# First weight chunk in halves ahead of the caches, and root factors of the inner norms multiplied in behind the projections

## The edit

- At the start the first chunk of `w_in_even` is loaded and split in two halves, with a signal for each. The third chunk moves ahead of the constants. GpSimd queues the convolution cache only when the first chunk has landed, and the cache pages when the third has.
- At both inner norms the rows are no longer normed before the projection. ScalarE makes `HH` of x times the gain, VectorE `HL`, and the projection starts on them; the sum of squares is made in two halves, one ahead of the first projection and one behind it.
- The root factor (one number for each token) is multiplied in behind the projection: in the FFN by VectorE to gate and up on their way out of PSUM; in the retention layer to the cosines and sines, to v as it is copied out, and to the gate tiles g.
- `s_cv`, `s_crt`, `s_cn` and `s_sel` are merged into other semaphores, and a block of the constants moves.

```diff
@@ sync (loads)
-            load_in(q, w_in_even[0], starts[0])
+            half = DK // 2
+            for i, done in enumerate((s_first, s_ring[0])):
+                sp.dma_start(as_in(chunk(q))[:, i * half:(i + 1) * half, :],
+                             icols(w_in_even[0], starts[0])[:, i * half:(i + 1) * half, :]).then_inc(done, 16)
             load_in(q + 1, w_in_even[0], starts[1])
+            load_in(q + 2, w_in_even[0], starts[2])
             sp.dma_start(C[:, P + 1:NCONST], const[:, P + 1:NCONST]).then_inc(s_const, 16)
-            for c0 in starts[2:]:
-                load_in(q + 2, w_in_even[0], c0)
+            for c0 in starts[3:]:
+                load_in(q + 3, w_in_even[0], c0)
                 q += 1
@@ gpsimd
+            nc.gpsimd.memset(U[:, :, 0:W - 1], 0.0).then_inc(s_zero, 1)
+            pool.wait_ge(s_ring[0], 16)
             for b in range(2):
                 pool.dma_start(CC[0:120, b, :], cache_conv[0, 4 * b:4 * b + 4].rearrange("b w c -> (b w) c"))\
                     .then_inc(s_cc, 16)
-            nc.gpsimd.memset(U[:, :, 0:W - 1], 0.0).then_inc(s_zero, 1)
+            pool.wait_ge(s_ring[2], 16)
@@ tensor
-            def sumsq(r):
-                for k in range(DK):
+            def sumsq(r, half):
+                for k in range(4 * half, 4 * half + 4):
...
 def project_first
                 for k in range(DK):
                     pe.wait_ge(s_hl, DK * r + k + 1)
                     for i, out in enumerate(outs):
+                        if k == 0:
+                            pe.wait_ge(s_xt, DK * r + 5 + i)
...
-            arrived(C_EVEN)
+            pe.wait_ge(s_first_lo, 1)
             wh, wl = (as_in(x) for x in parts(C_EVEN))
             for k in range(DK):
+                if k == DK // 2:
+                    arrived(C_EVEN)
...
-            sumsq(1)
+            sumsq(1, 0)
             project_first(C_FFN, (PB[0][:, 0:T], PB[1][:, 0:T]), s_gu, 1)
+            sumsq(1, 1)
             for c in range(FF // IC):
+                if c == 1:
+                    pe.wait_ge(s_rt, NT + 1)
                 if c >= 2:
-                    pe.wait_ge(s_hid, 2 * (c - 1))
+                    pe.wait_ge(s_gr, 4 * (c - 1))
...
-            sumsq(2)
+            sumsq(2, 0)
             project_first(C_ODD, (PB[0][:, 0:T], PB[1][:, 0:T]), s_rq, 2)
+            sumsq(2, 1)
...
 def scores(h)
                 if h < 2:
-                    pe.wait_ge(s_gs, h + 3)
+                    pe.wait_ge(s_gr, 2 * FT + h + 3)
@@ scalar, norm_act(r, q)
                 func(RS[:, 0, 0:1], eps, ACT.Sqrt).then_inc(s_ach, 1)
-                for i in range(4):
+                g = param_(("g1", "g2")[r - 1])
+
+                def squares(i):
                     act.wait_ge(s_xt, DK * r + 2 * i + 2)
-                    if i == 0:
-                        act.wait_ge(s_down, DOWN[r - 1][3] + 1)
                     func(SQ[:, 2 * i:2 * i + 2, :], XT[:, 2 * i:2 * i + 2, :], ACT.Square).then_inc(s_sq, 1)
+
+                squares(0)
+                squares(1)
+                if r == 1:
+                    act.wait_ge(s_down, DOWN[0][3] + 4)
+                for k in range(DK):
+                    act.wait_ge(s_xt, DK * r + k + 1)
+                    func(HH[:, k, :], XT[:, k, :], ACT.Copy, scale=g[:, k:k + 1]).then_inc(s_hh, 1)
+                squares(2)
+                squares(3)
+                prepare(q)
                 act.wait_ge(s_ms, r)
                 act.wait_ge(s_ach, 4 + r)
                 func(RS[:, 0, :], PB[4][:, 0:T], ACT.Sqrt, bias=eps).then_inc(s_rt, 1)
-                for k in range(DK):
-                    act.wait_ge(s_ht, NT + DK * (r - 1) + k + 1)
-                    func(HH[:, k, :], HT[:, k, :], ACT.Copy).then_inc(s_hh, 1)
-                prepare(q)
@@ scalar, start
-            prepare(0)
+            act.wait_ge(s_first, 16)
+            func(WH[:, 0, 0:CW // 2], chunk(0)[:, 0:CW // 2], ACT.Copy).then_inc(s_first_hi, 1)
+            act.wait_ge(s_ring[0], 16)
+            func(WH[:, 0, CW // 2:CW], chunk(0)[:, CW // 2:CW], ACT.Copy).then_inc(s_hi, 1)
@@ scalar, FFN and gates
-                    func(GA[:, j, :], PB[4 * (c % 2) + j][:, 0:T], ACT.Silu).then_inc(s_silu, 1)
+                    func(GA[:, j, :], GA[:, j, :], ACT.Silu).then_inc(s_silu, 1)
...
-                func(gate_tile(n), gate_bank(n), ACT.Silu).then_inc(s_gs, 1)
+                func(gate_tile(n), gate_tile(n), ACT.Silu).then_inc(s_gs, 1)
...
-                for i, n in enumerate(gates_in(h)):
-                    if i == 1 and h >= 1:
-                        gated_high(h - 1)
+                for n in gates_in(h - 1)[1:] if h >= 1 else ():
                     gate(n)
-                if h >= 5:
+                if h >= 1:
                     gated_high(h - 1)
+                for n in gates_in(h)[0:1]:
+                    gate(n)
@@ vector
-            def norm_dve(r, gain, q):
-                dve.wait_ge(s_rt, NT + r)
-                link(V.reciprocal(RS[:, 1, :], RS[:, 0, :]))
-                g = param_(gain)
-                for k in range(DK + 1):
-                    if k < DK:
-                        V.scalar_tensor_tensor(out=HT[:, k, :], in0=XT[:, k, :], scalar=g[:, k:k + 1],
-                                               in1=RS[:, 1, :], op0=ALU.mult, op1=ALU.mult).then_inc(s_ht, 1)
-                    if k >= 1:
-                        dve.wait_ge(s_hh, DK * r + k)
-                        V.tensor_tensor(HL[:, k - 1, :], HT[:, k - 1, :], full(HH[:, k - 1, :]), ALU.subtract)\
-                            .then_inc(s_hl, 1)
-                prepare(q)
+            def rows_low(r, k):
+                g = param_(("g1", "g2")[r - 1])
+                dve.wait_ge(s_hh, DK * r + k + 1)
+                V.scalar_tensor_tensor(out=HL[:, k, :], in0=XT[:, k, :], scalar=g[:, k:k + 1],
+                                       in1=full(HH[:, k, :]), op0=ALU.mult, op1=ALU.subtract).then_inc(s_hl, 1)
...
 def add_down(d)
+                    if d == 1 and half == 1:
+                        for k in range(4):
+                            rows_low(2, k)
                     dve.wait_ge(s_down, before + n * (half + 1))
                     for j in range(4):
                         x = XT[:, 4 * half + j, :]
                         V.tensor_tensor(x, x, PB[down_bank(d, half) + j][:, 0:T], ALU.add).then_inc(s_xt, 1)
+                        if d == 0 and half == 1:
+                            rows_low(1, j)
+                if d < 2:
+                    for k in range(4, DK):
+                        rows_low(d + 1, k)
...
-            norm_dve(1, "g1", C_FFN + 2)
+            prepare(C_FFN + 2)
+            dve.wait_ge(s_rt, NT + 1)
+            link(V.reciprocal(RS[:, 1, :], RS[:, 0, :]))
             for c in range(FF // IC):
+                for j in range(2):
+                    dve.wait_ge(s_gu, 4 * c + j + 1)
+                    V.tensor_tensor(GA[:, j, :], PB[4 * (c % 2) + j][:, 0:T], RS[:, 1, :], ALU.mult).then_inc(s_gr, 1)
                 prepare(C_FFN + 2 * c + 3)
                 for j in range(2):
+                    dve.wait_ge(s_gu, 4 * c + 2 + j + 1)
+                    if c >= 1:
+                        dve.wait_ge(s_hdl, 2 * c + j - 1)
+                    V.tensor_tensor(HF[:, j, :], PB[4 * (c % 2) + 2 + j][:, 0:T], RS[:, 1, :], ALU.mult)\
+                        .then_inc(s_gr, 1)
+                for j in range(2):
                     i = 2 * c + j
...
-                    V.tensor_tensor(HF[:, j, :], GA[:, j, :], PB[4 * (c % 2) + 2 + j][:, 0:T], ALU.mult)\
-                        .then_inc(s_hid, 1)
+                    V.tensor_tensor(HF[:, j, :], GA[:, j, :], HF[:, j, :], ALU.mult).then_inc(s_hid, 1)
...
+            dve.wait_ge(s_rt, NT + 2)
+            link(V.reciprocal(RN, RS[:, 0, :]))
+            factor = RN.rearrange("p (o n) -> p o n", o=1).to_broadcast([P, 2, T])
+            V.tensor_tensor(cos, cos, factor, ALU.mult)
+            link(V.tensor_tensor(sin, sin, factor, ALU.mult))
+
+            def scaled_gate(n):
+                dve.wait_ge(s_g, n + 1)
...
+                V.tensor_tensor(gate_tile(n), gate_bank(n), RN, ALU.mult).then_inc(s_gr, 1)
...
                 if c < H:
                     prepare(C_ODD + 8 + c + 3)
+                else:
+                    scaled_gate(2 * (c - H))
+                    scaled_gate(2 * (c - H) + 1)
             prepare(C_ODD + 19)
...
 loop over heads h
                 if h + 1 < H:
                     decayed_scores(h + 1)
+                for n in gates_in(h - 1)[1:] if h >= 1 else ():
+                    scaled_gate(n)
...
                 if h < H - 3:
                     prepare(C_ODD + 20 + h)
+                for n in gates_in(h)[0:1]:
+                    scaled_gate(n)
```

(110 more changed lines are left out.)

## What the kernel has to compute

```python
def rmsnorm(x, g):
    y = x * lax.rsqrt(jnp.mean(x * x, axis=-1, keepdims=True) + EPS)
    return y * g

# layer 0 (even)
a, gate, q, k, v = split(rmsnorm(x, norm_mix_even) @ w_in_even)     # first products of the kernel
u = a * sigmoid(gate)            # causal depthwise conv, layer norm, swish
                                 # q, k normed by head, stick-breaking attention with paged k/v caches
x += concat(conv, attention) @ w_out_even
h = rmsnorm(x, norm_ffn_even)                                       # inner norm 1
x += (silu(h @ w_gate) * (h @ w_up)) @ w_down

# layer 1 (odd)
q, k, v, g = split(rmsnorm(x, norm_mix_odd) @ w_in_odd)             # inner norm 2
q, k = rotary(q), rotary(k) * RET_DK ** -0.5
o = group_norm(retention(q, k, v, state))
x += (silu(g) * o) @ w_out_odd
x += top2_of_8_experts_swiglu(rmsnorm(x, norm_ffn_odd))             # mixture of experts (MoE)
```

## Baseline

| | |
|---|---|
| time, median of 3 runs | 1731.29 us (1729.17 to 1732.43) |
| time of the profiled execution | 1735.9 us |
| its span in the profile | 1734.2 us |
| TensorE (PE) busy | 1656.5 us (96%) |
| VectorE (DVE) busy | 1292.8 us (75%) |
| ScalarE (ACT) busy | 1056.6 us (61%) |
| GpSimd (POOL) busy | 82.1 us (5%) |
| granted TensorE clock, mean | 0.971 of full speed |
| DMA | 492.18 MB, mean 284 GB/s |
| chain that ended last | PE 89%, DVE 4%, ACT 4%, issue 1%, DMA 1% |

### Its profile

The page is one execution under the profiler, slowest core; times in us unless marked ns, Lnnn a source line. Parts: engine busy times, 40 slices in busy tenths (PEclk is TensorE's granted clock), DMA queues, the critical chain, the costliest instruction groups (busy, mean ns, idle before and its releaser), DMA issues.

```text
span 1734.2 us, 24151 instructions
## 1 busy us (share of the span) xinstructions
PE 1656.5 (96%) x9216; PEld 1413.3 (81%) x9216; DVE 1292.8 (75%) x1102; ACT 1056.6 (61%) x926; POOL 82.1 (5%) x95
## 2 busy tenths in 40 slices
PE   4999999999999999599999999999999999999998
PEld 3967989999898889478878878788788788788785
DVE  4777264544976476568888888888888888888888
ACT  4534244433354474367777777876877877777774
POOL 2024000000001000100000000000000000000200
PEclk9989699999999999889999999999999999999999
DMA  7534159855569325569999999999999999999993
GB/s 249 190 101 125 35 177 355 272 183 171 183 206 325 125 92 180 210 251 377 344 380 380 359 378 373 351 391 363 353 394 362 359 391 356 366 384 350 375 394 146
DMA packets 237509, 492.18 MB, mean 284 GB/s; under 512 B 8749, under 2 KB 66353, under 8 KB 237184
## 3 DMA queue, kind: packets, MB, share of 16 engines
q1 hardware_dynamic: 227944, 457.08, 73.4%
q0 software_dynamic: 9504, 34.24, 5.9%
HBM read 463.82 MB, written 27.95 MB: 284 GB/s over the span
## 4 chain that ended last, share of the span: by engine, by line
PE 89%; DVE 4%; ACT 4%; issue 1%; DMA 1%; POOL 0%; ACTq 0%; SPq 0%; DVEq 0%
PE bank L665 26%; PE bank L666 26%; PE bank L667 26%; PE bank L932 1%; PE bank L1195 1%; PE bank L807 1%; DMA ring<-in_w_in_even 1%; DVE WL L1656 1%; ACT WH L1552 1%; PE bank L849 1%; ACT L1552 1%; PE bank L1164 1%; PE bank L983 0%; PE bank L1099 0%; ACT moe_YE L1613 0%
## 5 line engine op out<-in xcount | busy, mean ns | idle before, releaser
L1656 DVE TENSOR_TENSOR WL<-moe_MORE,WH 128x2048 fp32r<-128x2048 f32 x192 | 439.3, 2291 | 88.3 <-ACT WH L1552 86.6
L1552 ACT ACTIVATE WH<-moe_MORE 128x2048 fp32r<-128x2048 f32 x192 | 367.5, 1917 | 155.3 <-PE bank L667 155.2
L1656 DVE TENSOR_TENSOR WL<-ring,WH 128x2048 fp32r<-128x2048 f32 x144 | 329.2, 2291 | 59.7 <-ACT WH L1552 59.7
L665 PE MATMUL bank<-WH,moe_XEH 128*128 128x512 f32 x896 | 361.0, 403 | 3.1 <-DVE moe_XEL L2029 2.2
L667 PE MATMUL bank<-WH,moe_XEL 128*128 128x512 f32 x896 | 355.2, 396 | 0.0
L666 PE MATMUL bank<-WL,moe_XEH 128*128 128x512 f32 x896 | 355.1, 396 | 0.0
L1552 ACT ACTIVATE WH<-ring 128x2048 fp32r<-128x2048 f32 x144 | 275.8, 1918 | 90.1 <-PE bank L667 90.1
L665 PE MATMUL bank<-HH,WH 128*128 128x264 f32 x960 | 281.0, 293 | 9.8 <-DVE HL L1648 7.9
L666 PE MATMUL bank<-HL,WH 128*128 128x264 f32 x960 | 277.0, 289 | 0.0
L667 PE MATMUL bank<-HH,WL 128*128 128x264 f32 x960 | 276.6, 288 | 0.0
L1633 DVE TENSOR_TENSOR WL<-ring,WH 128x2048 fp32r<-128x2048 f32 x80 | 181.1, 2263 | 128.1 <-ACT WH L1251 128.1
(11 more groups left out here) (337 smaller groups left out, 1812.3 us busy)
## 6 DMA issues: line engine op xcount, KB each, us to landing
moe_MORE<-in_moe_w_gate SPq DMA_DIRECT2D x72, 1024.0 KB, 6.0
moe_MORE<-in_moe_w_up SPq DMA_DIRECT2D x72, 1024.0 KB, 6.7
ring<-in_moe_w_down SPq DMA_DIRECT2D x64, 1024.0 KB, 6.6
moe_MORE<-in_moe_w_down SPq DMA_DIRECT2D x48, 1024.0 KB, 6.1
ring<-in_moe_w_gate SPq DMA_DIRECT2D x40, 1024.0 KB, 6.0
ring<-in_moe_w_up SPq DMA_DIRECT2D x40, 1024.0 KB, 6.6
ring<-in_w_in_odd SPq DMA_DIRECT2D x24, 1024.0 KB, 5.4
ring<-in_ffn_w_gate SPq DMA_DIRECT2D x11, 1024.0 KB, 8.6
```

Of the source, the lines that this page charges most:

```text
L665: mm(out, lh, rh, start=start, stop=False)
L1552: func(WH[:, q % WRING, :], chunk(q), ACT.Copy).then_inc(s_hi, 1)
L1656: V.tensor_tensor(WL[:, q % WRING, :], chunk(q), full(WH[:, q % WRING, :]), ALU.subtract)\
```

## Expected

The prediction took TensorE to bound nearly the whole kernel. Its terms, 10 us at the start, 6 and 3 at the norms, less 2 for added work, summed to 17 us off, so 1714 us, range 1707 to 1723.

## On the chip

Run time went down by 1.1%.

The changed kernel takes 1711.49 us (median; 1710.11 to 1713.64) against 1731.35 us before: 19.9 us less, ratio 0.9888 with a 95% interval of 0.9874 to 0.9902. The profiled execution of the changed kernel took 1712.87 us (span 1711.1), so it lies near its median, while the profiled one of before lay 4.6 us above its own. One number can't be understood without this: the stretch from the convolution to the first inner norm, which does the same work in all kernels here, was 124.1 us long in some profiled executions and 118.9 in others, by its granted clock, and stages are therefore compared from profile to profile, one stage at a time.

What follows compares the result with a forecast made beforehand.

Steps and rivals of the forecast that it cites:

- The start: Kernel start: with caches held back the first chunk lands near 11 us instead of 20.9; 10 us off, most of which lasts.
- the halves overlap the copies: Kernel start: the two halves of the first chunk overlap the copies; no size of its own within the 10 us.
- The first norm: First inner norm: projecting unnormed rows removes the 230.8 to 234.7 us gap and half clock behind, about 4 + 2 = 6 us.
- The second norm: Second inner norm: same gap, 434.35 to 438.29 us, but ScalarE arrives late and high parts queue behind it; 3 us off.
- The charge of 2 us: FFN, rotary and retention: 60 added VectorE multiplies, operations ahead of the rotary and a waiting weight split cost 2 us.
- The weight split that the prediction named: Ahead of the first retention scores: a weight split now waits for the fourth gate; part of the 2 us charged.
- The way to be slower: Held-back caches cost later what the start gained, all 60 multiplies on the path, 26 against 9 us: 1748 us; slower 0.04.

## Afterwards

### Why the prediction was right

The prediction was 1714 us (1707 to 1723), the measured time 1711.49 us against 1731.35 before. The main cause has two halves of about equal size, and they add up: the first weight chunk no longer shares the DMA engines with the caches, so that TensorE begins 10 us earlier, and at the inner norms TensorE waits little or not at all and does not fall to half clock behind the wait. With the start of the change alone the kernel took 1721.15 us (ratio 0.9944), with the norm part alone 1720.77 us (ratio 0.9938); the product is 0.9882, and the whole change measured 0.9888. The figures by stage below are differences between two profiles, which lie 23.1 us apart, 3.2 more than the medians.

**The start, forecast 10 us, measured 10.3.** With the start of the change alone it was 11.2. The step was that the caches queued by GpSimd share the DMA engines with the first chunk, and that holding them back would let the chunk land near 11 us instead of 20.9. That is what happened: with caches held back a whole chunk landed at 10.6 us and the first product came at 15.4 us instead of 25.7, and with the two waits of GpSimd taken out of the changed kernel the chunk was back at 20.8 us, the first product 8.2 us later, and the time 1717.75 us. So the held-back caches are the main cause of this half. The Trainium skill, DMA: Bandwidth & Descriptors, section "Issuing engines are not separate DMA queues", says that transfers started by ScalarE, SyncE or GpSimd end on the same 16 DMA engines and interleave; the trace agrees, a chunk that took 7.50 us from its issue with the caches held back took 17.83 us beside them.

The prediction also said that the halves overlap the copies. That part was worth little: with the first chunk loaded whole the first product came at 15.37 us, as with halves, and the 1.1 us lost behind it are about what the start varies by between profiles of the same code. Only while the chunk was late, with the two waits taken out, did the halves bring the first product forward, by 2.0 us. After the change the chunk no longer sets the first product. The parameters land at 8.2 us, ScalarE and VectorE norm the remaining rows to 12.1 us, and twelve turns on TensorE last until 15.5 us. The prediction did not have this path. The estimate of 10 us came out right because this path ended almost where the chunk's own did, and that is luck. What the third chunk's place ahead of the constants brought was not tried by itself; at the first product nothing is left for it.

**The first norm, forecast 6 us, measured 6.6.** Two things were to vanish, 3.9 us without a product while root, reciprocal and first normed tile were made, and the half clock behind, for which the prediction took 2 us. Both did, and with 24 products in 6 us, where full speed needs 3, the prediction's own rows already gave the half clock more than 2 us; the 6.6 us leave 2.7 for it. In the 6 us behind the old wait the granted clock was 0.50 (1.2 of 2.4 GHz) and TensorE got through 24 products; after the change there is no wait, the clock stays at 1.00 and 49 products pass in 6 us.

**The second norm, forecast 3 us, measured 4.0.** As forecast it gave less than the first, because ScalarE is late there with a weight copy and a table load, and the four low parts on VectorE (1.71 us) stand ahead of the add that frees the first bank. TensorE's wait for the first product of the projection fell from 4.0 to 1.1 us, which is the forecast 3; the rest of the gain is the half clock behind that wait, for which the prediction had no term here: from 438 to 441 us the granted clock was 0.50 before, and it stayed at 1.00 after. Nothing was lost in the rotary that follows: VectorE took on a reciprocal of 1.8 us and two multiplies of 0.7 us and was busy 49.5 of 54 us, but TensorE did not wait for it (49.0 us busy of the 49 up to the end of the rotary).

**The charge of 2 us, measured 2.2, but in another place than forecast for the most part.** It was made for 60 more multiplies on VectorE, for the operations ahead of the rotary, and for a weight split that now waits for the fourth gate ahead of the first retention scores. FFN and rotary cost nothing. The heads of the retention took 82.4 us instead of 80.2, in the changed kernel and with the norm part alone; with the start alone they took 80.2 as before. The waits of TensorE there, before and then after the change (line, releaser, total us, times, longest):

```profile
PE bank L1099 <- ACT SQ L1496: 5.6, 7, 1.5
PE bank L1060 <- issue: 0.3, 1, 0.3
```

```profile
PE bank L1121 <- ACT SQ L1528: 7.1, 7, 1.6
PE bank L1096 <- DVE odd_SC L1946: 0.5, 1, 0.5
PE bank L1082 <- issue: 0.3, 1, 0.3
```

The weight split that the prediction named costs 0.5 us, as a wait for the first decayed scores: VectorE begins it at 556.1 us, behind the fourth gate, and the scores behind it at 558.3. Another 1.5 us are seven waits for the squared outputs, longer in sum, in heads whose VectorE now also scales gates; which of its operations delays them was not taken apart. That the total came out near 2 us is luck.

**What the sum left out.** The v and gate projections of the retention became 3.4 us shorter, for which the prediction had no term. The norm part brings it (85.4 us with that part alone, 88.8 with the start alone). The windows of that stage, before and after (stretch, busy us, PEclk, DMA share, GB/s):

```profile
492.00:580.00 88.00, 84.12 (x711) 76.91 (x709) 55.41 (x61) 43.20 (x71) 10.67 (x12) 0.94 0.76 249
```

```profile
471.00:556.00 85.00, 80.71 (x716) 73.25 (x715) 56.84 (x64) 46.69 (x81) 10.67 (x12) 1.00 0.77 257
```

TensorE's busy time fell by 3.4 us for the same work, its idle time stayed (3.9 and 4.3 us), and the granted clock rose from 0.94 to 1.00: the whole difference is clock. Before, the granted clock was 0.50 from 554 to 557 us, behind a wait of 1.65 us, and from 571 to 578 us, behind one of 2.14; after, it stayed at 1.00, though TensorE waited 2.13 and 1.43 us at the same two places. All four kernels that were run with the norm part behave so, and the two without it as before. Why the clock held is open. The forecast sum would have been 1710.6 us with it.

**The way to be slower** that was named, caches missing later and all 60 multiplies on the path, did not come about: with the start alone the lead stayed the same from the first norm to the end, and in the FFN 44 multiplies of 0.42 us changed no wait of TensorE, which was the limit there all along.

### What to carry to other kernels

Before tuning the order of loads on one queue, look at what other engines have queued in the same microseconds: holding back transfers that are not needed for another 20 us was worth 8.2 us at the first product; splitting the first chunk moved it by 2.0 us while the chunk was late, and not at all once it was early. A factor that is constant along the contraction can be multiplied in behind a product, which takes root and reciprocal out of TensorE's way; count the saved wait together with the half clock that followed it, and pay for it on an engine that has idle time in that very stage. When a wait is removed, follow the path that comes next (here parameters and turns), for it sets what the gain can be.

### What the runs showed of the hardware that had not been expected

**GpSimd beside VectorE.** In the kernel before, VectorE needed 4.91 us to norm a tile of 8 rows x 1024, while GpSimd multiplied 128 x 1024 tiles. The same operation took 0.74 us where the two did not meet: in the changed kernel, whose GpSimd multiplies at 30.9 us, and with the norms alone, where the rows came earlier. VectorE and then GpSimd of the kernel before (start us, us, engine, line, operation):

```profile
16.48 4.91 DVE L1676 TENSOR_SCALAR even_QN_VT<-even_Z,even_S 8x1024 f32<-8x1024 f32 x1
...
17.10 3.75 POOL L563 TENSOR_TENSOR even_A<-C,R 128x1024 f32<-128x1024 f32 x2
```

It cost no time here, as the chunk came later still. The Trainium skill, GPSIMD Engine Reference, section "1. Specifications", says that GpSimd shares its SBUF interfaces with VectorE, with contention for VectorE instructions in a two-port mode or with two SBUF inputs; the 4.91 us against 0.74 fit this, but no run here shows in which mode the operation ran.

**The clock in a stretch that no edit touched.** From the first convolution product to the first sum of squares the work is the same in every kernel here, but the profiled executions fall into two lengths, with the granted clock: the kernel before, and the one with the norms alone.

```profile
102.92:227.01 124.09, 120.60 (x608) 99.73 (x609) 65.18 (x81) 43.27 (x51) 29.13 (x36) 0.79 0.28 86
```

```profile
104.10:223.01 118.91, 115.96 (x608) 96.73 (x609) 64.77 (x81) 43.27 (x51) 28.17 (x36) 0.83 0.30 90
```

The same 608 products take 5.2 us less at clock 0.83 than at 0.79. The kernel with the start alone and the one with the first chunk loaded whole had the short one too, the changed kernel and the one without held-back caches the long one. In the three long ones the granted clock is 0.50 for 19 us without a break (from 114 to 133 us in the kernel before); in the three short ones it is back at 1.00 in between (from 120 to 123 us with the norms alone). A single time can therefore be off by a quarter of the whole gain. The stages behind this stretch that no edit touched still compare to a tenth of a us (the FFN's down product took 65.7 us in both profiles). What decides between the two was not found.
